# One decode step of a hybrid trunk: a new order and new rooms in the mixing phase

## What was changed

- The first unit is block 9; blocks 15 to 10 and 8 to 0 follow.
- The loads of queries and of masks get semaphores of their own; TensorE waits for the first, VectorE for the second. The last two masks stored (blocks 4 and 3) are waited for only at their own load.
- Among ring places that free up equally early, one at either end of the ring is taken before one in the middle.
- The score of sample row r (C) comes three heads behind its K, not one, and goes to a score room instead of the bank that the sample part has for itself.
- A head's score pieces stand together, and the memory products and the sample event come behind them.
- The second block's queries and keys of the memory are loaded ahead of the values; the decay vector in DRAM is stored by block, and so read as one contiguous row.

```diff
-            sp.dma_start(d["g_scr"][0], gg).then_inc(gate_stored, 16)
+            sp.dma_start(d["g_scr"].rearrange("n (h q) -> h n q", h=AH), gg[:, :].rearrange("h (n q) -> h n q", q=P)).then_inc(gate_stored, 16)
...
-MIX_UNITS = [(0, i) for i in range(NB - 1, -1, -1)] + [(1, i) for i in range(NB) if i != NB // 2] + [(1, NB // 2)]
+MIX_UNITS = [(0, 9)] + [(0, i) for i in range(NB - 1, -1, -1) if i != 9] + [(1, i) for i in range(NB) if i != NB // 2] + [(1, NB // 2)]
...
         edges = {0, RING_COLS - size}
         for w in range(max(0, u - 4), u):
             edges |= {at[w] + unit_columns(w), at[w] - size}
-        place = min((lo for lo in edges if 0 <= lo <= RING_COLS - size), key=lambda lo: (last_shared(lo), lo))
+        place = min((lo for lo in edges if 0 <= lo <= RING_COLS - size), key=lambda lo: (last_shared(lo), 0 < lo < RING_COLS - size, lo))
...
     for r in range(SR):
-        at[step + 2 * r], at[step + 2 * r + 1] = ("K", r), ("C", r)
-    step += 2 * SR
+        at[step + 2 * r], at[step + 2 * r + 3] = ("K", r), ("C", r)
+    step += 2 * SR + 2
...
         for h in range(GQ):
             n = GQ * u + h
-            events.append(("S", n, 0))
+            events += [("S", n, q) for q in range(key_pieces(n))]
             events += memory.get(n, [])
             if n in sample:
                 events.append(sample[n])
-            events += [("S", n, q) for q in range(1, key_pieces(n))]
             events.append(("E", n))
...
             def load_mask(u):
                 p, i = u % 2, MIX_UNITS[u][1]
-                sp.dma_start(mk[p][:, 0:(i + 1) * P], d["mask"][i, :, 0:(i + 1) * P]).then_inc(a_loaded[p], 16)
+                if u == late_masks:
+                    done, count = mask_stored[-1]
+                    sp.wait_ge(done, count)
+                sp.dma_start(mk[p][:, 0:(i + 1) * P], d["mask"][i, :, 0:(i + 1) * P]).then_inc(mask_loaded[p], 16)
...
-            for done, count in mask_stored:
+            late_masks = min(u for u, (_, i) in enumerate(MIX_UNITS) if i in index_blocks()[-2:])
+            for done, count in mask_stored[:-1]:
                 sp.wait_ge(done, count)
...
             load_queries(1)
             load_mask(1)
+            load_first_memory(1)
             for g in range(KEY_GROUPS):
                 load_values(0, g)
-            load_first_memory(1)
             load_decay(sp, 1)
...
                 elif kind == "K":
                     pe.wait_ge(gathered[i % KS], 32 * (i // KS + 1))
                     if i:
-                        pe.wait_ge(s_added, i)
+                        pe.wait_ge(s_kT, i)
...
                     lo = P - 4 - 4 * i
+                    s = take_slot(e)
                     for kv in range(KV):
-                        ins = mm(pb[:, kv * TOPK:(kv + 1) * TOPK], qw[p][:, kv, lo:lo + P], skT[p][:, kv, :], start=True, stop=True)
-                    ins.then_inc(s_score, 1)
+                        ins = mm(s[:, kv * TOPK:(kv + 1) * TOPK], qw[p][:, kv, lo:lo + P], skT[p][:, kv, :], start=True, stop=True)
+                    ins.then_inc(slot_mm, 1)
...
-                    nc.vector.tensor_tensor(sx[:, :, 0:TOPK], bank, other, ALU.add).then_inc(s_added, 1)
+                    nc.vector.tensor_tensor(sx[:, :, 0:TOPK], bank, other, ALU.add).then_inc(slot_free[s], 1)
```

More of the change, by code:

```diff
@@ L1470, in numbered, with key_group_users @@
 def numbered(events):
-    return {k: n for n, k in enumerate(e for e in events if e[0] in ("S", "M1", "MT", "M2", "M3", "M4", "L"))}
+    return {k: n for n, k in enumerate(e for e in events if e[0] in ("S", "C", "M1", "MT", "M2", "M3", "M4", "L"))}
+def key_group_users(kv, g):
+    return [u for u, (k, i) in enumerate(MIX_UNITS) if k == kv and i // KEY_GROUP >= g]
 def prompt_mixing_phase(nc, c, d, first, load_first, inputs, load_inputs, load_memory, early):
@@ L1538, in prompt_mixing_phase @@
         par_loaded, sg_loaded, constant = sem("par_loaded"), sem("sample_gates_loaded"), sem("constant")
-        qk_loaded, v_loaded, g_loaded, a_loaded = ([sem(f"{n}_loaded{p}") for p in range(2)] for n in ("memory_qk", "memory_v", "decay", "a"))
+        qk_loaded, v_loaded, g_loaded, queries_loaded, mask_loaded = (
+            [sem(f"{n}_loaded{p}") for p in range(2)] for n in ("memory_qk", "memory_v", "decay", "queries", "mask"))
         slot_mm, slot_free = sem("slot_mm"), [sem(f"slot_free{x}") for x in range(SLOTS)]
@@ L1549, in prompt_mixing_phase @@
         s_loaded, s_zero, gathered = sem("sample_loaded"), sem("sample_zero"), [sem(f"gathered{x}") for x in range(KS)]
-        s_window, s_turned, s_kT, s_score, s_added = (
-            sem("sample_" + n) for n in ("window", "turned", "kT", "score", "added"))
+        s_window, s_turned, s_kT = (sem("sample_" + n) for n in ("window", "turned", "kT"))
         sv = Steps(sem("sample_vector"), "qa", "pick", "new", "max", "nmax", "rsum", "norm0", "norm1", "xT0", "xT1")
@@ L1596, in load_decay @@
                 return
-            rows = slice(i * P, (i + 1) * P)
-            eng.dma_start(gb[i % 2][:, :, :], d["g_scr"][0:1, :, rows].to_broadcast([P, AH, P])).then_inc(g_loaded[i % 2], 16)
+            eng.dma_start(gb[i % 2][:, :, :].rearrange("p h q -> p (h q)"), d["g_scr"][i:i + 1, :].to_broadcast([P, AH * P])
+                          ).then_inc(g_loaded[i % 2], 16)
         def store_oT(eng, u):
@@ L1638, in load_queries @@
                 src = d["qt"][lo:lo + GQ, :, rows].rearrange("t p q -> p t q") if i else d["first"][:, lo:lo + GQ, :]
-                sp.dma_start(bq[p], src).then_inc(a_loaded[p], 16)
+                sp.dma_start(bq[p], src).then_inc(queries_loaded[p], 16)
             def load_mask(u):
                 p, i = u % 2, MIX_UNITS[u][1]
-                sp.dma_start(mk[p][:, 0:(i + 1) * P], d["mask"][i, :, 0:(i + 1) * P]).then_inc(a_loaded[p], 16)
+                if u == late_masks:
+                    done, count = mask_stored[-1]
+                    sp.wait_ge(done, count)
+                sp.dma_start(mk[p][:, 0:(i + 1) * P], d["mask"][i, :, 0:(i + 1) * P]).then_inc(mask_loaded[p], 16)
             def load_keys(kv, g):
@@ L1684, in _ @@
                     u = e[1] // GQ
[L1685 to L1688, removed]
+                    for g in range(KEY_GROUPS):
+                        if u == key_group_users(0, g)[-1]:
+                            after_slot(sp, e)
+                            load_keys(1, g)
                     if u + 2 < UNITS_OF_MIX:
@@ L1693, in _ @@
                     load_memory_part(e[1], e[2])
-                elif e[0] == "O" and MIX_UNITS[e[1]][0] == 0 and MIX_UNITS[e[1]][1] % KEY_GROUP == 0:
-                    sp.wait_ge(o_mm, e[1] + 1)
-                    load_values(1, MIX_UNITS[e[1]][1] // KEY_GROUP)
+                elif e[0] == "O":
+                    for g in range(KEY_GROUPS):
+                        if e[1] == key_group_users(0, g)[-1]:
+                            sp.wait_ge(o_mm, e[1] + 1)
+                            load_values(1, g)
                 elif e == ("U", 1):
@@ L1787, in score_piece @@
                     if q == 0:
-                        pe.wait_ge(a_loaded[p], 32 * (u // 2 + 1))
+                        pe.wait_ge(queries_loaded[p], 16 * (u // 2 + 1))
                     pe.wait_ge(k_resident[kv][q], 16)
@@ L1825, in _ @@
                     lo = P - 4 - 4 * i
+                    s = take_slot(e)
                     for kv in range(KV):
-                        ins = mm(pb[:, kv * TOPK:(kv + 1) * TOPK], qw[p][:, kv, lo:lo + P], skT[p][:, kv, :], start=True, stop=True)
-                    ins.then_inc(s_score, 1)
+                        ins = mm(s[:, kv * TOPK:(kv + 1) * TOPK], qw[p][:, kv, lo:lo + P], skT[p][:, kv, :], start=True, stop=True)
+                    ins.then_inc(slot_mm, 1)
                 elif kind == "W" and i == 0:
-                    pe.wait_ge(s_added, SR)
+                    after_slot(pe, ("C", SR - 1))
                     pe.wait_ge(sv.sem, sv["qa"])
@@ L1933, in _ @@
                     if i >= 2:
-                        act.wait_ge(s_score, i - 1)
+                        slot_filled(act, ("C", i - 2))
                     nc.scalar.copy(skT[p], pb[:, :].rearrange("p (k s) -> p k s", k=KV)).then_inc(s_kT, 1)
@@ L1997, in window @@
                 if r >= 2:
-                    dve.wait_ge(s_score, r - 1)
+                    slot_filled(dve, ("C", r - 2))
                 nc.vector.tensor_copy(qw[r % 2][:, :, P - 4:P], sq[:, :, r].rearrange("p (k g) -> p k g", k=KV)
@@ L2020, in _ @@
                     else:
-                        dve.wait_ge(a_loaded[u % 2], 32 * (u // 2 + 1))
+                        dve.wait_ge(mask_loaded[u % 2], 16 * (u // 2 + 1))
                         if i % GQ == 0 and ring_after[u] >= 0:
@@ L2052, in _ @@
                 elif kind == "C":
-                    dve.wait_ge(s_score, i + 1)
-                    bank = pb[:, :].rearrange("p (k s) -> p k s", k=KV)
+                    s = slot_filled(dve, e)
```

(9 more changed lines are left out.)

## The program it belongs to

```python
D_MODEL = 1024; SEQ = 2048; DEC_BATCH = 8; DEC_SEQ = 4
A_HEADS = 4; A_DQK = 128; A_DV = 256            # matrix memory
B_HEADS = 8; B_KV = 2; B_HD = 128; TOPK_MAX = 256; Q_BLOCK = 128   # sparse attention

def sparse_attend(q, k_sel, v_sel, valid):      # prompt: per block of 128 queries; sample: per row
    s = einsum('btngd,btknd->btngk', q, k_sel) * B_HD ** -0.5
    s = where(valid, s, -inf)
    p = softmax(s, axis=-1)
    return einsum('btngk,btknd->btngd', p, v_sel)

def step(carry, blk):                           # matrix memory, chunk by chunk
    C, n, m = carry
    ...
    s = einsum('bhtd,bhsd->bhts', qb, kb) * dmat
    num = einsum('bhts,bhsv->bhtv', s, vb) + w_inter * einsum('bhvd,bhtd->bhtv', C, qb)
    ...
    C_new = w_prev * C + einsum('bhs,bhsv,bhsd->bhvd', w_s, vb, kb)
    return (C_new, n_new, m_new), h
```

## Where the time went without the edit

| | |
|---|---|
| time, median of 3 | 4016.35 us |
| profiled execution: time / span | 4015.9 us / 4014.2 us |
| PE busy | 3786.2 us (94%) |
| DVE / ACT / POOL busy | 2993.3 / 1412.6 / 1669.3 us |
| mean granted TensorE clock | 0.968 |
| mixing phase, first score to last product | 2208.16 to 3047.67 us |
| PE busy in 2250 to 3050 us | 682.8 of 800 us |
| PE busy (of 50) and granted clock, 2900 to 2950 us | 36.73 us, 0.86 |
| the same, 2950 to 3000 us | 30.37 us, 0.88 |
| PE busy products of scores L1792 / values L1805 | 280.0 / 272.0 us |

### Its profile

How to read it: one execution, slowest core, us unless ns; L and a number is a source line. 1 busy time by engine, 2 the same in 40 slices (tenths; PEclk the granted TensorE clock), 3 DMA queues, 4 the chain that set the end, 5 groups by cost and what they waited for, 6 DMA issues and landing times. The chain is left out here.

```text
span 4014.2 us, 56322 instructions
## 1 busy us (share of the span) xinstructions
PE 3786.2 (94%) x21590; PEld 2355.0 (59%) x21590; DVE 2993.3 (75%) x4154; ACT 1412.6 (35%) x2401; POOL 1669.3 (42%) x1529
## 2 busy tenths in 40 slices
PE   7899999999999999999998788989877999999999
PEld 4555555564456566666665466766555788854444
DVE  5589989689999999999996566666565577653333
ACT  5411211155334423433421456676543322111111
POOL 0000045459686656655654011244103666552111
PEclk9999999999999999999999899989987999999999
DMA  5312222420112121212111523464333755531111
GB/s 221 91 60 64 67 87 86 145 92 36 61 60 72 46 71 65 70 63 72 65 66 70 120 71 96 114 180 127 87 100 97 220 171 169 170 128 69 40 53 46
DMA packets 309154, 380.01 MB, mean 95 GB/s; under 512 B 74795, under 2 KB 234883, under 8 KB 305686
## 3 DMA queue, kind: packets, MB, share of 16 engines
q1 hardware_dynamic: 268490, 260.48, 22.1%
q0 software_dynamic: 19664, 86.31, 6.0%
q10 hardware_dynamic: 20736, 29.66, 2.3%
HBM read 245.79 MB, written 129.28 MB: 93 GB/s over the span
## 5 line engine op out<-in xcount | busy, mean ns | idle before, releaser
L1315 DVE MAX8 best<-score 128x8 f32<-128x384 f32 (+13 forms) x448 | 639.7, 1428 | 24.6 <-POOL score L1283 9.7
L1317 DVE MATCH_REPLACE8 score<-best,score 128x384 f32<-128x384 f32 (+13 forms) x448 | 631.1, 1409 | 0.0
L1805 PE MATMUL mix_po<-mix_ring,mix_v 32*128 32x128 f32 x8704 | 272.0, 282 | 63.4 <-DVE mix_ring L2042 39.2
L1792 PE MATMUL mix_slot<-mix_kT,early 128*128 128x512 f32 (+3 forms) x640 | 280.0, 560 | 43.2 <-ACT sm_C L1970 14.8
L1805 PEld LDWEIGHTS mix_po<-mix_ring,mix_v 32*128 32x128 f32 x8704 | 264.1, 197 | 78.9 <-DVE mix_ring L2042 41.2
L1072 PE MATMUL pr<-xnT,w_row 128*128 128x347 f32 (+1 forms) x960 | 298.8, 458 | 0.0
L396 PE MATMUL pg<-xnT,wt 128*128 128x416 f32 x800 | 283.1, 517 | 0.0
L1224 POOL TENSOR_TENSOR kT<-kT 128x347 f32<-128x347 f32 (+1 forms) x240 | 193.8, 807 | 212.0 <-ACT kT L1142 205.0
L1072 PEld LDWEIGHTS pr<-xnT,w_row 128*128 128x128 f32 x960 | 180.7, 190 | 106.6 <-issue 11.7
L1142 ACT COPY kT<-pr 128x347 f32<-128x347 f32 (+1 forms) x240 | 106.5, 445 | 352.4 <-PE pr L1072 342.2
L396 PEld LDWEIGHTS pg<-xnT,wt 128*128 128x128 f32 x800 | 153.2, 192 | 128.3 <-issue 128.2
(11 more groups left out here) (626 smaller groups left out, 7932.7 us busy)
## 6 DMA issues: line engine op xcount, KB each, us to landing
gt_scr<-kT SPq DMA_DIRECT2D x40, 694.0 KB, 3.3
out_gm<-gt_scr ACTq DMA_DIRECT2D x32, 520.0 KB, 4.8
gt_scr<-kT SPq DMA_DIRECT2D x20, 692.0 KB, 4.1
wt<-in_w_in SPq DMA_DIRECT2D x22, 512.0 KB, 4.1
w0a<-in_w_in SPq DMA_DIRECT2D x11, 1024.0 KB, 6.5
w_row<-in_w_in SPq DMA_DIRECT2D x10, 1024.0 KB, 6.6
qt_scr<-kT POOLq DMA_DIRECT2D x8, 1040.0 KB, 4.3
early<-ybt_scr SPq DMA_DIRECT2D x4, 2080.0 KB, 9.5
```

Source lines behind the costliest of these rows:

```text
L1315: nc.vector.max(best[:, :], sc).then_inc(top_step, 1)
L1317: nc.vector.match_replace(sc, best[:, :], sc, TAKEN).then_inc(top_step, 1)
L1792: mm(s[:, 0:width], bq[p][:, hh, :], kT[:, lo:lo + width], start=True, stop=True).then_inc(slot_mm, 1)
L1805: ins = mm(po[:, a, 0:GQ * BLK], v[rows, b, :], at[rows, :, BLK * b:BLK * b + BLK], start=b == 0, stop=b == blocks - 1)
```

## Forecast, written ahead of the run

TensorE was taken to set the pace, its idle time the possible gain: 26 + 4 + 19 + 8 + 5.6 + 2 + 3.5 = 68 us, less 10 us charged, leaves 58 us, so 3958 us, range 3935 to 3985.

## On the chip

The edit saved 2.2% of the run time.

The changed kernel takes 3928.69 us (median of 4 runs, 3925.49 to 3933.79); the kernel before, beside it, 4017.47 us (median of 4). The ratio is 0.9779, with a 95% interval of 0.9762 to 0.9796: 88.8 us less, and faster than the lower end of the predicted range.

A forecast was written before the change was run, and what follows sets the result against it.

The forecast's parts named there:

- the sum: Forecast total for TensorE's idle time from 2250 to 3050 us: 68 us gained, 10 us charged against it, leaving 58 us.
- TensorE's other idle time: Waits away from the tail: sample scores 19 us, memory products 8, second memory block 5.6, first mask 2, first transposes 3.5.
- Memory products behind the scores: Scores' waits for ACT (ScalarE): with memory products behind them ACT is less behind, so perhaps 8 of 14.8 us go.
- The edge places of the ring: At the tail: large late units alternate between ring ends, transposes run under the product before; nearly all of 25.9 us goes.
- The clock: At the tail: 4 us more from a granted clock that was 0.86 and 0.88 in the two waiting stretches.
- Sample scores: Waits for ACT's copy, 22.3 us in 8 places: three heads later the copy is long done, so 19 us go.
- the charge: Against the gain: 32 sample scores take turns in the three score rooms, emptied by DVE, 0.3 us each, 10 us.
- The first wait of TensorE: Phase start: the first mask wait of 12.6 us keeps most of itself, its load needing the latency; 2 us go.
- the first wait for transposes: Phase start: the first transposes cover 10 blocks in place of 16, saving about 3.5 us of the 39.2.
- the early load: Second memory block, loaded early: takes away a TensorE wait of 5.6 us.

## Review

### Why the prediction was wrong

The direction was right, the size was not: 58 us were forecast and 88.8 came, outside the range. The 30.8 us between them are nearly the 31.5 us of one part that the sum left out; of the parts in it, one gave some 18 us more and one some 15 us less than forecast, which nearly cancel.

**The main cause was missing from the sum.** The largest single part of the gain among those tried is the decay vector of the matrix memory, stored by block so that a partition reads one row of 2 KB instead of four rows of 512 bytes that stand 8 KB apart. With that part alone the kernel took 3986.0 us against 4017.45 (ratio 0.9912), and with the whole change but this part 3969.0 us. The prediction's sum has no term for it. Only once, for 3.7 us, did TensorE wait for something that had waited for this load. What else it makes is a burst of DMA traffic twice as long (10.3 us to landing against 5.4), and in such bursts TensorE stood still in the middle of its value products; packets of the instruction queue that came only at the end of the burst suggest that it had run dry of instructions. The waits of the kernel before had this as 24.3 us of idle time without a releaser; with the one row it was 5.7 us. With the shorter gaps TensorE's busy time fell by 8.7 us too. The step that failed is the list of TensorE's other idle time: the prediction counted only waits with a named releaser and put those 24.3 us, the second largest line of the list, at nothing without a reason.

**Memory products behind the scores were mis-sized, by a factor of three.** Of the 14.8 us that the prompt's scores waited for ScalarE's scaling, perhaps 8 were to go: with the memory products and the sample event alone moved behind a head's scores the kernel took 3991.7 us (ratio 0.9925), 25.8 us less. The 14.8 us went whole, and the sample copy (22.3 to 14.1 us), the scores' wait for VectorE (10.1 to 5.7) and the wait for the second memory block (5.6 to none) shrank too, against 8.5 us of new waits of the memory products and 6.0 us more without a releaser. ScalarE and VectorE work in the same order of events, so a product moved back can give slack to all that stands ahead of it; that this is why the other waits shrank is an argument, and no run sets it apart.

**The edge places of the ring: right mechanism, half the size.** The prediction counted 25.9 us of waits and 4 us of clock at the tail, where a ring place in the middle made TensorE score two large units and then wait for the transposes of both. With ring places at either end taken first, and nothing else changed, the transposes' wait fell from 39.2 to 13.2 us as forecast, but the kernel took 4002.05 us, a gain of 15.4: the gaps without a releaser rose from 24.3 to 36.6 us. The new ones stand at the tail, where the long waits were. That those waits had given the instructions time to come fits this, but isn't shown; nor did a run put the edge places and the one row together without the rest.

**The clock was undercounted and put down to the wrong waits.** The prediction gave 4 us, for two stretches at the tail. In the changed kernel the granted clock was 1.00 (2.4 GHz) from 2300 to 2900 us, and TensorE's busy time in the phase fell by 10.9 us. With the edge places alone the clock came back at the tail (0.97 and 1.00) but was 0.93 in place of 1.00 from 2850 to 2900 us, and busy time in the phase rose by 4.5 us; with the decay vector alone it fell by 8.7. With all of the change but the decay vector it was 6.7 us above that of the kernel before. A gap costs more than its length: after 6.19 us of standing still 103 instructions took 4.51 us at a granted clock of 0.69, and after 0.44 us the same 103 took 3.18 at 1.00.

**Sample scores: right in size, in part by luck.** 19 us of waits less 10 us for the rooms was the forecast; with the sample scores alone three heads late and in the score rooms the kernel took 4009.6 us, 7.8 us less by the medians and 0.24% by the ratio. All 22.3 us of waits went, and of the charge 6.5 us are waits for rooms; 4.6 us are a gap without a releaser that the sum didn't have.

**The start of the phase: two right, one not.** The first wait of TensorE fell from 12.6 to 10.8 us in the changed kernel (forecast: by 2), and the first wait for transposes from 12.2 to 8.2 (forecast: by 3.5). The 5.6 us for the second memory block's queries and keys vanished, but they vanish with the event order alone as well. In the changed kernel waits of 4.1 us for VectorE and 4.8 us for the decayed scores of the memory stand around that place, where 0.9, 5.6 and 3.7 stood before; with the event order alone they are 4.9 and 4.4. So the early load had next to nothing left to give.

The four parts tried alone give 0.40, 0.24, 0.75 and 0.88% by their ratios, 2.27% together, where the whole change gives 2.21%; by the medians 80.4 of 88.8 us. That is additive within the intervals. The remaining parts (block nine first, late masks, the early load) weren't run alone.

### What to carry to other kernels

Idle time without a releaser in the middle of a long run of small instructions is a cost like any other: look at what the DMA queues do at that moment, and try a shorter burst, even if hardly anybody waits for its loads. When a waiting event is moved in a list that all engines follow, count what it frees on every engine. Here a small vector read by all partitions was best stored as the reader wants it, and nearly as well with its pieces near each other in DRAM.

### What the runs showed of the hardware

- The same 256 KB, read as four rows of 512 bytes by each of 128 partitions, landed after 10.3 us with the rows 8 KB apart and after 6.5 us with them 576 bytes apart; as one row of 2 KB, after 5.4 us. The distance mattered more than the number of rows.
- A product of values stopped behind its 345th instruction for 6.19 us under the long burst and for 0.44 us under the short one, with no semaphore to wait for that the profile shows. The granted clock of the 103 instructions behind was 0.69 and 1.00.
- Taking waits out of TensorE's way made these stops longer in total: 24.3 us before, 36.6 with the ring's waits gone, 30.3 with the memory products moved. With the decay vector read as one row they were 5.7 us.
